# Fetching each 2 MB weight chunk of the front part in two halves

## The diff under test

Each chunk is fetched in two transfers, one for the first half of its k tiles and one for the second, and each half of a slot has a semaphore of its own. A modulation waits for the first half, makes 8 of its 16 matmuls, waits for the second half and makes the other 8; its k tiles are taken in another order, so that the first 8 matmuls use k tiles 0 to 3. ScalarE waits for the first half ahead of quarter 0 of a projection chunk and for the second ahead of quarter 2. The other products wait for both halves, as before for the whole.

```diff
-        slot_loaded = [sem(f"slot{s}_loaded") for s in range(NSLOT)]
+        slot_loaded = [[sem(f"slot{s}_half{h}_loaded") for h in range(2)] for s in range(NSLOT)]
...
-                sp.dma_start(dst, source(kind, b)).then_inc(slot_loaded[slot_of(n)], 16)
+                src = source(kind, b)
+                for h in range(2):
+                    ks = slice(h * shape // 2, (h + 1) * shape // 2)
+                    sp.dma_start(dst[:, ks, :], src[:, ks, :]).then_inc(slot_loaded[slot_of(n)][h], 16)
...
-            def wait_chunk(n):
-                pe.wait_ge(slot_loaded[slot_of(n)], 16 * loads_up_to(n))
+            def wait_chunk(n, halves_of=(0, 1)):
+                for h in halves_of:
+                    pe.wait_ge(slot_loaded[slot_of(n)][h], 16 * loads_up_to(n))
...
             def modulation(n, b):
 
                 for turn_ in range(KD // TILES):
+                    wait_chunk(n, (turn_,))
                     for tile in range(TILES):
-                        k = tile * (KD // TILES) + turn_
+                        k = turn_ * TILES + tile
...
             for n in range(len(ADA_COLS)):
-                wait_chunk(n)
                 modulation(n, n).then_inc(mod_done, 1)
...
             def later(f):
                 n = CHUNKS.index(("ada", ADA_LATER[f]))
-                wait_chunk(n)
...
             def rounded_quarter(q):
                 n = SPLIT[q // QUARTERS]
-                if q % QUARTERS == 0:
-                    act.wait_ge(slot_loaded[slot_of(n)], 16 * loads_up_to(n))
+                if q % 2 == 0:
+                    act.wait_ge(slot_loaded[slot_of(n)][q % QUARTERS // 2], 16 * loads_up_to(n))
```

## What the kernel has to compute

```python
mod = silu(c) @ w_ada + b_ada                    # w_ada: 1024 x 6144
sh1, sc1, gt1, sh2, sc2, gt2 = split(mod, 6)
h = rmsnorm(x, g_pre_mix) * (1 + sc1) + sh1
z = h @ w_in                                     # w_in: 1024 x 5632: q, k, v, pool input, gates
y_a = diff_attention(q, k, v) @ w_proj_a         # 1024 x 1024
y_b = multiscale_pool(u) @ w_proj_b              # 512 x 1024
x = x + gt1 * rmsnorm((gate_a * y_a + gate_b * y_b) @ w_out, g_post_mix)
h = rmsnorm(x, g_pre_ffn) * (1 + sc2) + sh2
f = sum over 32 experts of comb[:, e] * (swiglu(h @ w1[e] + b1[e]) @ w2[e] + b2[e])   # top 4 of 32
x = x + gt2 * rmsnorm(f, g_post_ffn)
```

## Where the time went without the edit

| | us |
|---|---|
| median of 3 runs (lowest, highest) | 1363.32 (1362.71, 1363.36) |
| the profiled execution's own time | 1360.9 |
| its span in the profile | 1359.1 |

### One profiled run, no edit

How to read it: one execution, slowest core, us unless ns; L and a number is a source line. 1 busy time by engine, 2 the same in 40 slices (tenths; PEclk the granted TensorE clock), 3 DMA queues, 4 the chain that set the end, 5 groups by cost and what they waited for, 6 DMA issues and landing times.

```text
span 1359.1 us, 20522 instructions
## 1 busy us (share of the span) xinstructions
PE 1236.6 (91%) x7543; PEld 539.8 (40%) x7544; DVE 362.0 (27%) x884; ACT 262.6 (19%) x623; POOL 28.4 (2%) x24
## 2 busy tenths in 40 slices
PE   4898999989999899988889998888899988889995
PEld 1775676744333333322233433222333322223431
DVE  2544577554121112111111112111112111112113
ACT  1534465342111111111111111111111111111111
POOL 0007000000000000000000000000000000000000
PEclk9899999998999999999999999999999999999998
DMA  9989734570799989999997999999979999998995
GB/s 333 356 310 347 279 126 142 190 247 1 291 409 410 372 332 410 410 409 410 410 410 276 410 410 409 410 410 409 399 301 410 410 410 409 409 410 308 411 409 221
DMA packets 138018, 470.43 MB, mean 346 GB/s; under 512 B 9021, under 2 KB 9610, under 8 KB 137866
## 3 DMA queue, kind: packets, MB, share of 16 engines
q1 hardware_dynamic: 137466, 468.41, 88.6%
q10 hardware_dynamic: 528, 1.70, 0.3%
HBM read 469.04 MB, written 1.05 MB: 346 GB/s over the span
## 4 chain that ended last, share of the span: by engine, by line
PE 45%; DMA 24%; SPq 24%; issue 3%; DVE 2%; ACT 1%; DVEq 0%; ACTq 0%
PE ps L884 25%; SPq L501 23%; DMA ring<-in_w_exp_dram 20%; PE pss L632 2%; PE pss L634 2%; PE pss L633 2%; PE pss L814 2%; DMA ring<-in_w_ada_dram 2%; PE ps L876 2%; DMA ring<-in_w_in_dram 1%; PE pss L917 1%; PE ps L632 1%; PE pss L601 1%; PE ps L633 1%; PE ps L634 1%
## 5 line engine op out<-in xcount | busy, mean ns | idle before, releaser
L884 PE MATMUL ps<-ring,xe 128*64 128x512 f32 x2368 | 546.6, 599 | 43.4 <-DMA ring<-in_w_exp_dram 40.7
L884 PEld LDWEIGHTS ps<-ring,xe 128*64 128x64 f32 x2368 | 159.5, 136 | 358.8 <-issue 233.0
L884 PE MATMUL ps<-ring,aT 128*64 128x512 f32 x1184 | 274.4, 598 | 25.4 <-DMA ring<-in_w_exp_dram 24.8
L1758 DVE TENSOR_SCALAR zg<-ps 128x256 f32<-128x256 f32 x74 | 31.4, 425 | 493.7 <-PE ps L884 493.7
L884 PEld LDWEIGHTS ps<-ring,aT 128*64 128x64 f32 x1184 | 79.7, 136 | 186.7 <-issue 143.9
L1253 ACT ACTIVATE sg<-zg 128x256 f32<-128x256 f32 x74 | 30.9, 417 | 443.6 <-DVE zg L1758 443.6
L1779 DVE SCALAR_TENSOR_TENSOR ye_lo<-ps,wslot,ye_hi 128x512 fp32r<-128x512 f32 x37 | 27.8, 751 | 320.8 <-ACT ye_hi L1278 320.8
L1052 ACT ACTIVATE aT<-ps 128x256 f32<-128x256 f32 x74 | 28.4, 384 | 282.5 <-PE ps L908 282.5
L1379 DVE TENSOR_TENSOR p_lo<-ring,p_hi 128x1024 fp32r<-128x1024 f32 x52 | 67.7, 1312 | 56.4 <-ACT p_hi L1052 54.2
L632 PE MATMUL pss<-p_hi,hT_hi 128*128 128x512 f32 x144 | 59.8, 415 | 8.4 <-DVE p_lo L1379 8.4
L1052 ACT ACTIVATE p_hi<-ring 128x1024 fp32r<-128x1024 f32 x52 | 54.3, 1059 | 58.6 <-PE pss L634 29.1
(11 more groups left out here) (270 smaller groups left out, 869.8 us busy)
## 6 DMA issues: line engine op xcount, KB each, us to landing
ring<-in_w_exp_dram SPq DMA_DIRECT2D x384, 1024.0 KB, 18.2
ring<-in_w_ada_dram SPq DMA_DIRECT2D x12, 2048.0 KB, 10.0
ring<-in_w_in_dram SPq DMA_DIRECT2D x11, 2048.0 KB, 11.7
ring<-in_w_proj_a_dram SPq DMA_DIRECT2D x2, 2048.0 KB, 8.7
ring<-in_w_out_dram SPq DMA_DIRECT2D x2, 2048.0 KB, 8.3
ring<-in_w_proj_b_dram SPq DMA_DIRECT2D x1, 2048.0 KB, 7.4
x<-in_x_dram SPq DMA_DIRECT2D x2, 512.0 KB, 10.1
gt<-in_b_ada_dram SPq DMA_DIRECT2D x2, 512.0 KB, 12.0
```

The costliest lines, as they stand in the source:

```text
L884: last = nc.tensor.matmul(bank(b)[tile * SLOTS:(tile + 1) * SLOTS, :], lhs, rhs[:, cols + tile * COLS:cols + (tile + 1) * COLS], start=sta ...
L1758: nc.vector.tensor_scalar(zg[:, :], z[:, 0:COLS:2], LIMIT, None, ALU.min).then_inc(gate_ready, 1)
```

## A guess before measuring

The prediction took transfers as nearly the limit in the first 150 us (DMA engines 94%, 84% and 98% busy); gains of 1.0, 3.1 and about 1 us sum to 5.1 us, giving 1358.3 us, range 1353.5 to 1362.3.

## Measured

About level: a run takes 0.28% less time than it did.

| | before | with the change |
|---|---|---|
| median of 15 runs, us (lowest to highest) | 1363.47 (1360.25 to 1366.26) | 1359.66 (1355.85 to 1362.19) |
| span of the profiled execution, us | 1359.1 | 1356.6 |

The ratio is 0.9972 with a 95% interval of 0.9962 to 0.9983: 3.8 us faster, somewhere between 2.3 and 5.2 us.

The account below looks back on a forecast made before the run.

Parts of the forecast that it names:

- The seventh chunk would be begun 3.1 us earlier: Seventh projection chunk, landing at 125.27 us: half of its 2.1 MB takes 3.1 us at 341 GB/s, so rounding starts earlier.
- Behind it TensorE sets the pace: From the seventh projection chunk's rounding on, TensorE sets the pace, so the 3.1 us gained there count in full.
- 1.0 us at the fourth modulation chunk: Chunk landing at 31.94 us: half of the 1.92 us of matmuls run before its last half lands, 1.0 us gained.
- About 1 us from slots of the ring that come free earlier: Before 96 us: first two quarters are split before the last half lands, freeing slots earlier; about 1 us of engine idle.
- The expert stage passes the gain on one for one: Expert stage starts when the front ends; its TensorE-bound head and transfer-bound rest shift with it, full 5.1 us kept.
- The rival: Front's transfer queue: halves land together, 17 extra transfers cost some 0.3 us each, 5 us lost, 1368 us; slower 0.05.

## Afterwards

### Why the prediction was right, and what it missed

The main cause of the measured 3.8 us is one wait: TensorE had run dry before the seventh projection chunk, and with the halves that chunk's rounding by ScalarE, which TensorE's products wait for, starts on the first half. With every chunk in two halves but only this one begun on its first half, the kernel took 0.9975 of the time before (0.9960 to 0.9989), practically all of the change's 0.9972. With every chunk but this one begun on its first half it took 0.9991 (0.9978 to 1.0004). With halves fetched but each product waiting for both, it took 1.0001 (0.9992 to 1.0010), so smaller transfers as such gain nothing.

The executions can be laid side by side from the first projection product on, which leaves out the chance ahead of it. The front part ends with the first gather of the expert stage, the 48 matmuls that pick the first expert's tokens. Times in us, each a difference of two starts in the trace of one execution:

| kernel | first product to the seventh chunk's first product | from there to the first gather of the expert stage | sum |
|---|---|---|---|
| before | 88.7 | 181.8 | 270.5 |
| halves fetched, both awaited | 88.4 | 182.5 | 270.9 |
| all but the seventh begun on a half | 88.2 | 181.5 | 269.7 |
| before, TensorE kept busy in the wait | 88.3 | 180.0 | 268.2 |
| only the seventh begun on a half | 85.2 | 179.9 | 265.1 |
| the change | 85.0 | 179.9 | 264.9 |
| the change, second execution | 85.3 | 180.1 | 265.4 |

Point by point:

- **The seventh chunk would be begun 3.1 us earlier.** Right. In the first of these columns every kernel that begins it on a half is 3.0 to 3.7 us ahead of every kernel that waits for it whole. From the issue of the chunk's transfer to its rounding alone it took 8.7 to 9.3 us in the three that begin on a half and 11.7 to 11.9 in the four that do not, so the half itself is worth 2.4 to 3.3 us. The size came from half of 2.1 MB at the rate of the transfer-bound stretch, and that rate held: 347 GB/s with halves, 341 with whole chunks. The Trainium skill, DMA: Bandwidth & Descriptors, Rules for kernel authors, asks for 1 MiB or more in one DMA for the highest bandwidth; these halves are just that large, and the trace agrees, with no loss of rate.
- **Behind it TensorE sets the pace.** Right: what was gained at the seventh chunk stayed gained up to the first gather. With TensorE kept busy in the wait the second stretch took 180.0 us behind a late chunk, with the change 179.9 behind an early one.
- **The clock.** This term was missing. Before, TensorE was idle for 3.38 us ahead of the chunk's first product, and some 1.3 us into its work the granted clock fell from 1.00 to 0.50 (1.2 instead of 2.4 GHz), so that the matmuls came every 0.43 us instead of every 0.23 for some 3 us. With the change it idles 0.82 us and the clock stays at 1.00. When 14 unused matmuls filled the idle stretch of the kernel before, the clock stayed up too, and the second column shrank from 181.82 to 179.96 us with the chunk as late as ever. Of these 1.9 us, 1.6 show in the products of the chunk's first quarter, 3.22 us instead of 4.78. So the clock gives about a third of what the front gained from the first product on. In every trace the clock goes with the wait: those 12 products and what follows them up to the second quarter took 4.78 or 4.79 us in the three that idle 3.4 to 3.7 us, and 3.18 to 3.22 us in the four that do not. The Trainium skill, TensorE: Matmul & The Clock Gate, Part 1, says that "the default state is throttled, and activity releases the throttle"; the traces agree at this chunk, with 0.50 behind the idle stretch and 1.00 where it was short or filled, but not everywhere: the next point has 0.50 behind a shorter one.
- **1.0 us at the fourth modulation chunk, as half of its matmuls can run before its last half lands.** At full clock the matmuls behind the last landing did fall from 1.92 to 1.07 us, 0.85 us. It can't be found in the sum: two executions of the changed kernel reached the first projection product at 39.75 and 41.35 us, the kernel before at 40.20. The step that failed is that these matmuls run at one speed. Behind that landing the granted clock was 1.00 in some executions and 0.50 in others, whichever the kernel: behind idle stretches of 1.06 and 1.19 us, the 16 small matmuls that follow these took 1.95 us in the first execution of the changed kernel and 3.58 in the second, which alone makes 1.6 us.
- **About 1 us from slots of the ring that come free earlier.** Not borne out as a gain of the time. With all chunks but the seventh begun on their halves the sum in the table is 0.8 us under that of before, and the time's interval includes no change.
- **The expert stage passes the gain on one for one.** Right, by a test: three unused 2 MB fetches ahead of everything put off the first gather by 17.0 to 19.1 us (against two executions of the changed kernel) and the end by 17.4 us between the medians, 18.5 by the ratios to the kernel before. That the first pair of traces showed 6.1 us at the first gather and 2.5 us at the end goes by no cause that these traces show: from the first gather to the end the executions took 1048.4 (before), 1052.0 and 1049.2 (the change, twice), 1048.8 (only the seventh), 1050.3 (all but the seventh), 1052.1 (both halves awaited), 1050.1 (TensorE kept busy), 1050.7 (the three unused fetches), in no order by the change.
- **The rival: the halves land together, and 17 extra issues cost 0.3 us each in a queue without slack, 1368 us.** Fallen: with halves fetched and both awaited the time was 1.0001 of before. An extra issue took even more than 0.3 us of SyncE's time, 0.92 us for two halves against 0.37 for a whole chunk, but no work waited for it that the time shows. Nor do the halves land together: with the change the rounding of the sixth chunk began at 100.78 us and waited for the second half until 103.92.

So the forecast of 5.1 us less was right in sign and in its largest term. Its two doubtful terms, 1.0 us at the modulation and 1 us from earlier slots, came to nothing that the time shows, and the clock's 1.6 to 1.9 us, which it did not have, stands in their place; that the sum was near in spite of it is in part luck. One thing stays open: the front gains 5.1 to 6.0 us from the first product on in the traces of the change against those of before and of both halves awaited, while the timed runs say 3.8, with an interval that ends at 5.2, and 3.9 when both kernels were timed again, with one that ends at 5.7. The two can just be reconciled. The clock behind the idle stretch need not fall in every execution, but in all three traces with the long wait it does.

### What to carry to other kernels

Where a transfer-bound stretch fed a chain, splitting a transfer paid here at the wait where the consumer had truly run dry and a compute-bound stretch followed; there it was worth the landing time of the part that need not be awaited, some 3 us, and at the other waits of the same backlog next to nothing. Look at what the consumer's clock does behind such a wait, since a shorter idle stretch can be worth more than its length. Compare fronts from a common event on, and take more than one trace, before a difference of 2 us is read as cause.

### What the runs showed of the hardware

- Fetching 2 MB in two transfers of 1 MB with separate semaphores cost nothing that could be measured: 1.0001 of the time (0.9992 to 1.0010), though the issue of two took SyncE 0.92 us instead of 0.37.
- In the kernel before, TensorE's clock fell some 1.3 us after the idle stretch of 3.38 us had ended, not within it (0.7 to 1.3 us in the three traces with such a stretch), so that it was the products of the late chunk that ran at 0.43 us each. With 14 unused matmuls in the stretch it did not fall.
- A short idle stretch is no sign that the clock stays up. In two executions of the same kernel, behind an idle stretch of 1.19 us in one and 1.06 in the other at about 32 us, the granted clock fell to 0.50 in the first and stayed at 1.00 in the second. There 8 modulation matmuls took 1.65 or 1.07 us and the 16 small ones behind them 3.58 or 1.95, and the first projection product came 1.6 us apart.
